# Row sums and wide roots for eight RMS norms of a two-model transformer kernel

## The chip, the cores and the metric

The kernel runs on one core of one Trainium2 chip, in one launch. The metric is device time in microseconds. Engines are named as the profile does: PE is TensorE (PEld its weight loads), DVE is VectorE, ACT is ScalarE, POOL is GpSimd, SP issues the DMAs.

## The reference, cut to what matters

256 tokens of width 1024 go through six layers in float32. Four layers are an attention of some kind, a squared-ReLU MLP of 4096 hidden units and a gate; two more layers hold a SwiGLU unit of 2816, a mixer and a second SwiGLU unit. Ahead of each of the four MLPs and the four gated units stands an RMS norm:

```python
def rmsnorm(x, g):
    y = x * lax.rsqrt(jnp.mean(x * x, axis=-1, keepdims=True) + 1e-6)
    return y * g
...
y = sqrelu_mlp(rmsnorm(x, g[2]), mlp_w1[i], mlp_w2[i])         # square(relu(h @ w1)) @ w2
...
h = h + 0.5 * swiglu(rms_norm(h, ln_ffn1[l]), w13[l], w2[l])   # (silu(gate) * up) @ w2
```

The factor of a token is one number, the same for all 1024 features. So a product with the weights can be made of x * g, and the factor applied to what comes out.

## The kernel before, in words

**Layout.** x is held turned, `xT`: 128 partitions are features of one of eight chunks, and the 256 tokens lie along the free axis. Products are made in three parts: each float32 operand is split into a rounded high half and a low half, and high x high, high x low and low x high are added in PSUM. Weights come as strips of 128x2048 elements through a ring of four slots: SP loads a strip (`raw`), ScalarE rounds it (`act_hi`, L447, writes `wh`), VectorE subtracts (`dve_lo`, L457, writes `wl`), TensorE reads both. ScalarE may round strip n+4 only when TensorE has read strip n. Each engine's order is written out by hand, function by function (`pe_mlp`, `act_mlp`, `dve_mlp`, and the same for `glu`), with semaphores between them.

**The norm.** `act_scaled` and `dve_scaled` write x * g as high and low halves; ScalarE squares two chunks at a time (L638), and POOL adds the squares chunk by chunk (L614). Ahead of an MLP VectorE makes the last two additions (L626, L628), ahead of a gated unit POOL makes them (L619). What is left is `sqs[:, 0, :]`, 128 partitions x 256 tokens, still to be summed over the partitions.

Then, at each of the eight sites:
- `pe_added_sums` (L634): two fp32 products with a column of ones give the sum of each token on its own partition, 128x2 (bank 7). The profile shows four instructions, since an fp32 product is two.
- `act_std` (L642): ScalarE takes the square root of the mean, 128x2.
- `dve_rstd` (L654): VectorE takes the reciprocal, 128x2, `r2`.
- `pe_spread` (L602): two fp32 products of `r2`, repeated over 128 columns, with the identity put the factor of token t at column t on all partitions, 128x256 in bank 7. TensorE makes them in the middle of the next strip's product (`pe_wide`, L516 and L520), through its `between` argument.
- `dve_spread` (L649): VectorE copies them into `st`, 128x256.

**MLP.** `pe_pair` makes hidden strips 0 and 1 into banks 0 and 1, then come the sums, strip 2 with the spread inside it, and the first down product (`pe_down_rows`, L474 to L476), which wants the hidden rows of strip 0. `dve_mlp` takes the reciprocal, splits one strip, copies the spread factors, multiplies ReLU by `st` for strips 0 and 1 (L929, out of PSUM); ScalarE squares (L913) and rounds; VectorE squares (L940) and writes the low half (L942, `s_hl`), for which the first down product waits.

**Gated unit.** `pe_pair` makes the gate and the up part of strip 0 into banks 0 and 1, then come the sums, and `h(1)`: the gate of strip 1 into bank 2, with the spread inside, and its up part into bank 0, which waits until VectorE has taken both parts of strip 0 out of PSUM (L1168 and L1171, each multiplied by `st`). `dve_glu` takes the reciprocal, splits one strip, copies the spread factors and makes those two. `act_glu` takes the root, then rounds two strips. In the last gated unit of the kernel `pe_x_rows` (L1049) also turns x back to rows for the output, the last quarter of it right behind the spread, and ScalarE copies it (L1055) between its roundings.

```python
def dve_glu(E):
    dve_rstd(E)
    dve_lo(E)
    dve_spread(E, 7)
```

Of the kernel before, what the change touches and what calls it, by code (L numbers as in the profile page):

```python
# [13 lines left out]
ACT = mybir.ActivationFunctionType  # L14
# [3 lines left out]
D = 1024  # L18
S = 256
NT = S // P  # L20
DC = D // P
# [117 lines left out]
def build(nc, d, out, stop=None):  # L139
    ctx = ExitStack()  # L140
    with ctx:
# [14 lines left out]
        ones = sb("ones", [P, P])  # L156
# [4 lines left out]
        st = sb("st", [P, S])  # L161
        sm = sb("sm", [P, 652])
        ps = ctx.enter_context(nc.psum_tensor("ps", [P, 8, 512], F32))
# [434 lines left out]
        def pe_spread(E, b, s):  # L598

            E.eng.wait_ge(s_rt, E.next(s_rt))  # L600
            for q in range(NT):
                last = nc.tensor.matmul(ps[:, b, q * P:(q + 1) * P], r2[:, q:q + 1].to_broadcast([P, P]), ident[:, :], start=True, stop=True)  # L602
            last.then_inc(s, E.adds(s))
# [26 lines left out]
        def pe_added_sums(E, b, s=s_qv):  # L630

            E.eng.wait_ge(s, E.next(s))
            for q in range(NT):
                last = nc.tensor.matmul(ps[:, b, S + q:S + q + 1], sqs[:, 0, q * P:(q + 1) * P], ones[:, 0:1], start=q == 0, stop=q == 1)  # L634
            last.then_inc(s_ss, E.adds(s_ss))

        def act_square(E, pair, src, s=s_sq):
            nc.scalar.activation(sq[:, 2 * pair:2 * pair + 2, :], src, ACT.Square).then_inc(s, E.adds(s))  # L638

        def act_std(E, nch, b):  # L640
            E.eng.wait_ge(s_ss, E.next(s_ss))
            nc.scalar.activation(std, ps[:, b, S:S + 2], ACT.Sqrt, scale=1.0 / (nch * P), bias=epsc).then_inc(s_std, E.adds(s_std))  # L642
# [9 lines left out]
        def dve_rstd(E):  # L652
            E.eng.wait_ge(s_std, E.next(s_std))
            nc.vector.reciprocal(r2, std).then_inc(s_rt, E.adds(s_rt))  # L654
# [221 lines left out]
        def pe_mlp(E):  # L876

            back, hs0 = E.n.get(s_hr, 0), E.n.get(s_hs, 0)

            def h(u, between=None):  # L880
                if u == 3:
                    E.eng.wait_ge(s_hr, back + 2)
                if u >= 4:
                    E.eng.wait_ge(s_hs, hs0 + u - 3)
                pe_wide(E, 2 - 2 * (u % 2), s_md, between, 3)

            def spread():
                pe_spread(E, 7, s_rs)
            E.eng.wait_ge(s_pth, E.next(s_pth))
            E.eng.wait_ge(s_ptl, E.next(s_ptl))  # L890
            pe_embed(E, s_emb)
            pe_pair(E, 0, s_md, lambda k: pe_rows_later(E, k))
            pe_added_sums(E, 7)
            E.eng.wait_ge(s_emv, E.next(s_emv))
            h(2, spread)
            E.eng.wait_ge(s_st, E.next(s_st))
            for u in range(N_MLP):
                pe_down_rows(E, u, N_MLP, s_mm, 3)
                if u + 3 < N_MLP:
                    h(u + 3)  # L900
            E.skip(s_hh, N_MLP)
            E.skip(s_hr, N_MLP)
            E.skip(s_hs, N_MLP - 2)

        def act_mlp(E):

            act_std(E, DC, 7)
            act_hi(E)
            act_hi(E)
            E.skip(s_rs)  # L910
            for u in range(N_MLP):
                E.eng.wait_ge(s_hr, E.next(s_hr))
                nc.scalar.activation(hh[:, u % 3], rr[:, u % 2], ACT.Square).then_inc(s_hh, E.adds(s_hh))  # L913
                if u >= 2:
                    act_hi(E)
                if u >= 2 and u < N_MLP - 1:
                    act_hi(E)
                if u == N_MLP - 1:
                    act_hi(E)
                    act_hi(E)  # L920

        def dve_mlp(E):

            dve_rstd(E)
            dve_lo(E)
            dve_spread(E, 7)

            def relu(u):
                nc.vector.scalar_tensor_tensor(out=rr[:, u % 2], in0=bank(u) if u < 2 else rr[:, u % 2], scalar=0.0, in1=st[:, :].unsqueeze(1).to_broadcast([P, 2, S]),  # L929
                                               op0=ALU.max, op1=ALU.mult).then_inc(s_hr, E.adds(s_hr))  # L930
            for u in range(2):
                E.eng.wait_ge(s_md, E.next(s_md))
                relu(u)
            for u in range(N_MLP):
                if u >= 2:
                    dve_halves(E, 2 - 2 * (u % 2), rr[:, u % 2])
                    relu(u)
                    dve_lo(E)
                E.eng.wait_ge(s_hh, E.next(s_hh))
                nc.vector.tensor_tensor(rr[:, u % 2], rr[:, u % 2], rr[:, u % 2], ALU.mult).then_inc(s_d, E.adds(s_d))  # L940
                E.eng.wait_ge(s_d, E.sofar(s_d))
                nc.vector.tensor_tensor(hl[:, u % 3], rr[:, u % 2], hh[:, u % 3].bitcast(F32), ALU.subtract).then_inc(s_hl, E.adds(s_hl))  # L942
                if u < N_MLP - 1:
                    dve_lo(E)
                else:
                    dve_lo(E)
                    dve_lo(E)
# [123 lines left out]
        def pe_glu(E, s_up, final=False, high=True):  # L1071

            base, tgs, hs0 = E.n.get(s_hr, 0), E.n.get(s_tg, 0), E.n.get(s_hs, 0)

            def h(u, between=None):
                if u >= 2:
                    E.eng.wait_ge(s_hs, hs0 + 2 * u - 3)
                pe_wide(E, 2, s_md, between)
                if u >= 2:
                    E.eng.wait_ge(s_hs, hs0 + 2 * u - 2)  # L1080
                else:
                    E.eng.wait_ge(s_tg, tgs + 1)
                    E.eng.wait_ge(s_hr, base + 1)
                pe_wide(E, 0, s_md)

            def spread():
                pe_spread(E, 7, s_rs)
                if final:
                    pe_x_rows(E, 3)
            pe_pair(E, 0, s_md, high=high)  # L1090
            pe_added_sums(E, 7, s_qr)
            if final:
                for i in range(3):
                    pe_x_rows(E, i)
            h(1, spread)
            E.eng.wait_ge(s_st, E.next(s_st))
            if final:
                E.eng.wait_ge(s_xt, 4)
            for u in range(N_GLU):
                pe_down_rows(E, u, N_GLU, s_up, glu=True)  # L1100
                if u + 2 < N_GLU:
                    h(u + 2)
            E.skip(s_hr, N_GLU)
            E.skip(s_tg, N_GLU)
            E.skip(s_hs, 2 * N_GLU - 2)
            if final:
                return
            E.eng.wait_ge(s_ywa, E.next(s_ywa, 2))
            for b in range(4):
                if b == 2:  # L1110
                    E.eng.wait_ge(s_ywd, E.next(s_ywd, 2))
                for c in (2 * b, 2 * b + 1):
                    for q in range(NT):
                        o = ps[:, b, (c % 2) * S + q * P:(c % 2) * S + (q + 1) * P]
                        last = nc.tensor.transpose(o, orow[:, q, c * P:(c + 1) * P], ident[:, :])
                last.then_inc(s_yt, E.adds(s_yt))

        def act_glu(E, final=False):

            act_std(E, DC, 7)  # L1120
            act_hi(E)
            if final:
                for i in range(3):
                    act_x_rows(E, i)
            act_hi(E)
            if final:
                act_x_rows(E, 3)
            E.skip(s_rs)
            for u in range(N_GLU):
                if u:  # L1130
                    act_hi(E)
                E.eng.wait_ge(s_tg, E.next(s_tg))
                nc.scalar.activation(tg[:, u % 2], gr[:, u % 2], ACT.Tanh, scale=0.5).then_inc(s_hh, E.adds(s_hh))
                if u:
                    act_hi(E)
                E.eng.wait_ge(s_u, E.next(s_u))
                nc.scalar.activation(hh[:, u % 4], gr[:, u % 2], ACT.Copy).then_inc(s_hh, E.adds(s_hh))
                if u:
                    act_hi(E)

            if final:
                return
            for q in range(NT):
                E.eng.wait_ge(s_dn, E.next(s_dn))
                nc.scalar.activation(orow[:, q, 0:512], ps[:, 4 + 2 * q, :], ACT.Copy).then_inc(s_ywa, E.adds(s_ywa))
                E.skip(s_dn)
# [7 lines left out]

        def dve_glu(E):

            dve_rstd(E)
            dve_lo(E)
            dve_spread(E, 7)
            rstd = st[:, :].unsqueeze(1).to_broadcast([P, 2, S])  # L1160
            for u in range(N_GLU):
                g, t = gr[:, u % 2], tg[:, u % 2]
# [2469 lines left out]
```

## Time and profile before

| | us |
|---|---|
| median of 3 runs | 2923.14 (2921.84 to 2924.23) |
| span of the profiled execution | 2922.5 |
| TensorE busy, weight loads busy | 2894.0, 2608.8 |
| VectorE busy | 2134.7 |
| ScalarE busy | 1532.3 |
| GpSimd busy | 60.9 |

The page gives no time for the profiled execution beside its span, first to last instruction; the median of the timed runs lies 0.64 us above that span. The mean granted TensorE clock over the span is 0.992 of full speed. Matmuls are pipelined, so a matmul's duration is longer than the distance to the next one's start: distances between starts say how long the stream is held, durations say when a result is there. In a timeline row the columns are the start (us from the span's start), the time, engine, line, operation, the tiles written and read, shapes, and how many instructions are merged.

### The profile page before, as it was taken

The page shows a single profiled execution, that of the slowest core. Times are in us where ns is not written, and L with a number is a line of the kernel's source. Part 1 is how long each engine was busy: PE and PEld are TensorE (multiplying, and loading weights), DVE is VectorE, ACT ScalarE, POOL GpSimd, SP SyncE. Part 2 cuts the span into 40 slices and gives each one's busy share as a digit, 9 for nine tenths or more (in the row PEclk, how much of TensorE's full clock was granted, in tenths as well). Part 3 has the DMA queues.
Part 4 walks back from the last instruction along what each step waited for, and adds up shares of the span by engine and source line. Part 5 has one row for each costly group of instructions (what it writes and reads, how often), then busy time and mean ns, then how long its engine had stood idle before and what let it go on. Part 6 is the DMA issues. An engine that isn't in the chain of part 4 may idle for free.

```text
span 2922.5 us, 44430 instructions
## 1 busy us (share of the span) xinstructions
PE 2894.0 (99%) x18670; PEld 2608.8 (89%) x18670; DVE 2134.7 (73%) x2548; ACT 1532.3 (52%) x2087; POOL 60.9 (2%) x55
## 2 busy tenths in 40 slices
PE   9999999999999999999999999999999999999999
PEld 8888988888998899888988989998888898999988
DVE  5777776776757776776877886658778779765776
ACT  6644565544654456644544854644454466465543
POOL 0000001000000000000100000000000000000000
PEclk9999999999999999999999999999999999999999
DMA  7456441564535553565564544536546554453553
GB/s 243 141 173 202 152 156 60 173 202 152 173 127 196 187 173 127 172 202 180 188 193 158 174 134 153 150 116 202 187 166 208 179 157 142 148 141 124 188 191 112
DMA packets 383192, 482.47 MB, mean 165 GB/s; under 512 B 33201, under 2 KB 330335, under 8 KB 382992
## 3 DMA queue, kind: packets, MB, share of 16 engines
q1 hardware_dynamic: 381832, 477.22, 50.2%
q8 instruction: 148, 2.42, 0.3%
q0 software_dynamic: 560, 2.13, 0.2%
q14 instruction: 52, 0.43, 0.0%
q10 hardware_dynamic: 600, 0.27, 0.0%
HBM read 478.47 MB, written 1.08 MB: 164 GB/s over the span
## 4 chain that ended last, share of the span: by engine, by line
PE 90%; DVE 5%; ACT 3%; issue 1%; POOL 0%; DMA 0%; ACTq 0%; DVEq 0%
PE ps L474 18%; PE ps L476 17%; PE ps L475 17%; PE ps L516 17%; PE ps L520 9%; DVE wl L457 2%; PE ps L1500 1%; ACT wh L447 1%; PE ps L2603 1%; PE ps L863 1%; PE ps L864 1%; PE ps L867 1%; ACT ar L1354 1%; PE ps L787 1%; PE ps L1287 0%
## 5 line engine op out<-in xcount | busy, mean ns | idle before, releaser
L457 DVE TENSOR_TENSOR wl<-raw,wh 128x2048 fp32r<-128x2048 f32 (+1 forms) x462 | 1035.6, 2246 | 339.4 <-ACT wh L447 339.2
L447 ACT ACTIVATE wh<-raw 128x2048 fp32r<-128x2048 f32 (+1 forms) x462 | 859.7, 1874 | 433.4 <-PE ps L516 213.8
L516 PE MATMUL ps<-ahl,wh 128*128 128x512 f32 x2176 | 562.0, 393 | 0.1
L474 PE MATMUL ps<-ahl,wh 128*128 128x256 f32 x1848 | 533.1, 288 | 1.2 <-DVE ahl L715 0.7
L476 PE MATMUL ps<-ahl,wl 128*128 128x256 f32 x1848 | 524.4, 284 | 0.0
L475 PE MATMUL ps<-ahl,wh 128*128 128x256 f32 x1848 | 524.3, 284 | 0.0
L516 PEld LDWEIGHTS ps<-ahl,wh 128*128 128x128 f32 x2176 | 390.5, 189 | 69.3 <-issue 1.3
L474 PEld LDWEIGHTS ps<-ahl,wh 128*128 128x128 f32 x1848 | 355.8, 193 | 8.7 <-issue 5.4
L475 PEld LDWEIGHTS ps<-ahl,wh 128*128 128x128 f32 x1848 | 356.1, 193 | 0.3 <-issue 0.2
L476 PEld LDWEIGHTS ps<-ahl,wl 128*128 128x128 f32 x1848 | 355.7, 192 | 0.0
L474 PE MATMUL ps<-wh,ar_r 128*128 128x512 f32 (+1 forms) x856 | 330.3, 386 | 1.4 <-ACT ar L3205 1.4
L476 PE MATMUL ps<-wh,ar_r 128*128 128x512 f32 (+1 forms) x856 | 329.6, 385 | 0.0
L475 PE MATMUL ps<-wl,ar_r 128*128 128x512 f32 (+1 forms) x856 | 329.5, 385 | 0.0
L520 PEld LDWEIGHTS ps<-ahl,wl 128*128 128x128 f32 x2176 | 297.0, 190 | 21.4
L520 PE MATMUL ps<-ahl,wl 128*128 128x256 f32 x2176 | 304.3, 282 | 0.0
L913 ACT ACTIVATE ar_r<-ar 128x512 fp32r<-128x512 f32 x64 | 40.2, 631 | 346.8 <-DVE ar L929 346.8
L474 PEld LDWEIGHTS ps<-wh,ar_r 128*128 128x128 f32 (+1 forms) x856 | 158.9, 186 | 34.7 <-ACT ar L3205 1.8
L476 PEld LDWEIGHTS ps<-wh,ar_r 128*128 128x128 f32 (+1 forms) x856 | 158.9, 186 | 32.5
L475 PEld LDWEIGHTS ps<-wl,ar_r 128*128 128x128 f32 (+1 forms) x856 | 158.9, 186 | 32.2
L474 PE MATMUL ps<-wh,ahl 128*128 128x512 f32 (+2 forms) x496 | 172.4, 348 | 0.5 <-ACT ar L2200 0.3
L476 PE MATMUL ps<-wh,ahl 128*128 128x512 f32 (+2 forms) x496 | 168.7, 340 | 0.0
L475 PE MATMUL ps<-wl,ahl 128*128 128x512 f32 (+2 forms) x496 | 168.7, 340 | 0.0
(439 smaller groups left out, 4003.3 us busy)
## 6 DMA issues: line engine op xcount, KB each, us to landing
raw<-in_ffn_w SPq DMA_DIRECT2D x264, 512.0 KB, 4.4
raw<-in_mlp_w SPq DMA_DIRECT2D x256, 512.0 KB, 4.5
raw<-in_w_in SPq DMA_DIRECT2D x124, 512.0 KB, 4.6
raw<-in_da_w_in SPq DMA_DIRECT2D x48, 512.0 KB, 5.4
raw<-in_ple_gate_w SPq DMA_DIRECT2D x32, 512.0 KB, 4.3
raw<-in_w_ssd_out SPq DMA_DIRECT2D x32, 512.0 KB, 4.2
raw<-in_fox_w_in SPq DMA_DIRECT2D x24, 512.0 KB, 4.7
raw<-in_nsa_w_in SPq DMA_DIRECT2D x20, 512.0 KB, 4.8
```

The lines of the kernel that those rows point to most:

```text
L447: nc.scalar.activation(wh[:, slot, 0:sizes[n]], raw[:, slot, 0:sizes[n]], ACT.Copy).then_inc(s_hi, E.adds(s_hi))
L457: nc.vector.tensor_tensor(wl[:, slot, 0:sizes[n]], raw[:, slot, 0:sizes[n]], wh[:, slot, 0:sizes[n]].bitcast(F32), ALU.subtract).then_inc( ...
L474: nc.tensor.matmul(o, wa, xa, start=start, stop=False)
L475: nc.tensor.matmul(o, wa, xb, start=False, stop=False)
L476: return nc.tensor.matmul(o, wb, xa, start=False, stop=stop)
L516: last = nc.tensor.matmul(o, a[:, k, c], ahl[:, k].rearrange("p a t -> p (a t)"), start=k == 0, stop=k == DC - 1)
L520: nc.tensor.matmul(o[:, 0:S], b[:, k, c], ah[:, k], start=False, stop=False)
L787: last = nc.tensor.transpose(o, orow[:, q, c * P:(c + 1) * P], ident[:, :])
L863: nc.tensor.matmul(o, hh[:, u % ring, k, t], a[:, k, w], start=u == 0 and k == 0, stop=False)
L864: nc.tensor.matmul(o, hh[:, u % ring, k, t], b[:, k, w], start=False, stop=False)
L867: last = nc.tensor.matmul(o, hl[:, u % ring, k, t], a[:, k, w], start=False, stop=u == n - 1 and k == 1)
L913: nc.scalar.activation(hh[:, u % 3], rr[:, u % 2], ACT.Square).then_inc(s_hh, E.adds(s_hh))
```

## The change

At the eight sites the two products for the sums, the 128x2 root, the 128x2 reciprocal, the spread and the copy go. In their place one fp32 product of a 128x128 matrix of ones with `sqs[:, 0, :]` puts each token's sum at its column on all partitions (bank 7, 256 columns). ScalarE takes the root of these 128x256 into `st`, and VectorE the reciprocal of `st` in place. On VectorE the strip's split now comes ahead of the wait for the root, and the reciprocal behind it. Attention norms and the mixers' norms keep the old form.

```diff
--- before.py
+++ after.py
@@ -634,6 +634,21 @@
                 last = nc.tensor.matmul(ps[:, b, S + q:S + q + 1], sqs[:, 0, q * P:(q + 1) * P], ones[:, 0:1], start=q == 0, stop=q == 1)
             last.then_inc(s_ss, E.adds(s_ss))
 
+        def pe_row_of_sums(E, b, s=s_qv):
+
+
+            E.eng.wait_ge(s, E.next(s))
+            nc.tensor.matmul(ps[:, b, 0:S], ones[:, :], sqs[:, 0, :], start=True, stop=True).then_inc(s_ss, E.adds(s_ss))
+
+        def act_row_of_roots(E, b):
+            E.eng.wait_ge(s_ss, E.next(s_ss))
+            nc.scalar.activation(st[:, :], ps[:, b, 0:S], ACT.Sqrt, scale=1.0 / D, bias=epsc).then_inc(s_std, E.adds(s_std))
+
+        def dve_row_of_roots(E):
+            E.eng.wait_ge(s_std, E.next(s_std))
+            nc.vector.reciprocal(st[:, :], st[:, :]).then_inc(s_st, E.adds(s_st))
+            E.eng.wait_ge(s_st, E.sofar(s_st))
+
         def act_square(E, pair, src, s=s_sq):
             nc.scalar.activation(sq[:, 2 * pair:2 * pair + 2, :], src, ACT.Square).then_inc(s, E.adds(s))
 
@@ -884,15 +899,13 @@
                     E.eng.wait_ge(s_hs, hs0 + u - 3)
                 pe_wide(E, 2 - 2 * (u % 2), s_md, between, 3)
 
-            def spread():
-                pe_spread(E, 7, s_rs)
             E.eng.wait_ge(s_pth, E.next(s_pth))
             E.eng.wait_ge(s_ptl, E.next(s_ptl))
             pe_embed(E, s_emb)
             pe_pair(E, 0, s_md, lambda k: pe_rows_later(E, k))
-            pe_added_sums(E, 7)
+            pe_row_of_sums(E, 7)
             E.eng.wait_ge(s_emv, E.next(s_emv))
-            h(2, spread)
+            h(2)
             E.eng.wait_ge(s_st, E.next(s_st))
             for u in range(N_MLP):
                 pe_down_rows(E, u, N_MLP, s_mm, 3)
@@ -904,10 +917,9 @@
 
         def act_mlp(E):
 
-            act_std(E, DC, 7)
+            act_row_of_roots(E, 7)
             act_hi(E)
             act_hi(E)
-            E.skip(s_rs)
             for u in range(N_MLP):
                 E.eng.wait_ge(s_hr, E.next(s_hr))
                 nc.scalar.activation(hh[:, u % 3], rr[:, u % 2], ACT.Square).then_inc(s_hh, E.adds(s_hh))
@@ -921,9 +933,8 @@
 
         def dve_mlp(E):
 
-            dve_rstd(E)
             dve_lo(E)
-            dve_spread(E, 7)
+            dve_row_of_roots(E)
 
             def relu(u):
                 nc.vector.scalar_tensor_tensor(out=rr[:, u % 2], in0=bank(u) if u < 2 else rr[:, u % 2], scalar=0.0, in1=st[:, :].unsqueeze(1).to_broadcast([P, 2, S]),
@@ -1083,16 +1094,14 @@
                     E.eng.wait_ge(s_hr, base + 1)
                 pe_wide(E, 0, s_md)
 
-            def spread():
-                pe_spread(E, 7, s_rs)
-                if final:
-                    pe_x_rows(E, 3)
+            def last_rows():
+                pe_x_rows(E, 3)
             pe_pair(E, 0, s_md, high=high)
-            pe_added_sums(E, 7, s_qr)
+            pe_row_of_sums(E, 7, s_qr)
             if final:
                 for i in range(3):
                     pe_x_rows(E, i)
-            h(1, spread)
+            h(1, last_rows if final else None)
             E.eng.wait_ge(s_st, E.next(s_st))
             if final:
                 E.eng.wait_ge(s_xt, 4)
@@ -1117,7 +1126,7 @@
 
         def act_glu(E, final=False):
 
-            act_std(E, DC, 7)
+            act_row_of_roots(E, 7)
             act_hi(E)
             if final:
                 for i in range(3):
@@ -1125,7 +1134,6 @@
             act_hi(E)
             if final:
                 act_x_rows(E, 3)
-            E.skip(s_rs)
             for u in range(N_GLU):
                 if u:
                     act_hi(E)
@@ -1154,9 +1162,8 @@
 
         def dve_glu(E):
 
-            dve_rstd(E)
             dve_lo(E)
-            dve_spread(E, 7)
+            dve_row_of_roots(E)
             rstd = st[:, :].unsqueeze(1).to_broadcast([P, 2, S])
             for u in range(N_GLU):
                 g, t = gr[:, u % 2], tg[:, u % 2]
```

## Rows read from the trace of the kernel before

**Rows 1.** The page's first part: busy time, share of the span, instructions of each engine

```profile
PE 2894.0 (99%) x18670; PEld 2608.8 (89%) x18670; DVE 2134.7 (73%) x2548; ACT 1532.3 (52%) x2087; POOL 60.9 (2%) x55
```

**Rows 2.** Timeline of VectorE, MLP site of layer 0 (start us, us, engine, line)

```profile
155.45 2.29 DVE L457 TENSOR_TENSOR wl<-raw,wh 128x2048 fp32r<-128x2048 f32 x1
...
158.49 2.27 DVE L457 TENSOR_TENSOR wl<-raw,wh 128x2048 fp32r<-128x2048 f32 x1
160.68 0.42 DVE L649 COPY st<-ps 128x256 f32<-128x256 f32 x1
161.13 1.29 DVE L929 SCALAR_TENSOR_TENSOR ar<-ps,st 128x512 f32<-128x512 f32 x2
...
163.25 0.69 DVE L942 TENSOR_TENSOR ar_r<-ar,ar_r 128x512 fp32r<-128x512 f32 x1
```

**Rows 3.** Timeline of TensorE, the same site

```profile
157.57 0.50 PE L634 MATMUL ps<-ones,ar 128*128 128x1 f32 x4
157.93 1.17 PE L516 MATMUL ps<-ahl,wh 128*128 128x512 f32 x4
...
159.41 0.60 PE L602 MATMUL ps<-ident,sm 128*128 128x128 f32 x4
159.77 0.72 PE L520 MATMUL ps<-ahl,wl 128*128 128x256 f32 x4
...
164.05 0.47 PE L474 MATMUL ps<-wh,ar_r 128*128 128x512 f32 x1
```

**Rows 4.** Timeline of VectorE, second gated unit, in brackets idle time and its releaser

```profile
1992.90 2.29 DVE L457 TENSOR_TENSOR wl<-raw,wh 128x2048 fp32r<-128x2048 f32 x1 [1.64 <-ACT wh L447]
1995.11 0.42 DVE L649 COPY st<-ps 128x256 f32<-128x256 f32 x1
...
1996.17 0.68 DVE L1171 TENSOR_TENSOR ar<-ps,st 128x512 f32<-128x512 f32 x1
```

**Rows 5.** Timeline of TensorE's weight loads, the same unit

```profile
1996.92 0.76 PEld L516 LDWEIGHTS ps<-ahl,wh 128*128 128x128 f32 x4 [0.44 <-issue]
```

**Rows 6.** Fp32 products: TensorE's groups by form, then one pair in the timeline

```profile
L3035 PE MATMUL ps<-ar 128*128 128x256 f32 x32 | 8.2, 380 | 0.0
L2638 PE MATMUL ps<-ar 128*128 128x512 f32 x16 | 8.2, 592 | 0.0
...
1694.02 1.02 PE L2638 MATMUL ps<-ar 128*128 128x512 f32 x2
```

**Rows 7.** ScalarE's groups by form (busy us, mean ns, idle us before)

```profile
L1243 ACT ACTIVATE ar<-ps,sm 128x256 f32<-128x256 f32 x24 | 10.0, 469 | 8.5 <-PE ps L476 8.5
L642 ACT ACTIVATE sm<-ps,sm 128x2 f32<-128x2 f32 x14 | 3.7, 263 | 36.7 <-PE ps L634 34.8 <-PE ps L593 1.9
```

**Rows 8.** VectorE's groups by form, reciprocals of two widths

```profile
L654 DVE RECIPROCAL sm<-sm 128x2 f32<-128x2 f32 x14 | 2.3, 166 | 27.4 <-ACT sm L642 27.4
L2360 DVE RECIPROCAL ar<-ar 128x240 f32<-128x240 f32 x1 | 1.7, 1652 | 0.0
```

**Rows 9.** Timeline of ScalarE, MLP site of layer 0

```profile
155.21 1.91 ACT L447 ACTIVATE wh<-raw 128x2048 fp32r<-128x2048 f32 x1
...
161.88 1.20 ACT L913 ACTIVATE ar_r<-ar 128x512 fp32r<-128x512 f32 x2
```

**Rows 10.** Last gated unit, timelines of VectorE and TensorE

```profile
2750.90 0.68 DVE L1171 TENSOR_TENSOR ar<-ps,st 128x512 f32<-128x512 f32 x1
2752.26 2.00 PE L516 MATMUL ps<-ahl,wh 128*128 128x512 f32 x8
```

**Rows 11.** ScalarE's groups by form, the rounding of weight strips

```profile
L447 ACT ACTIVATE wh<-raw 128x2048 fp32r<-128x2048 f32 x444 | 842.5, 1911 | 422.9 <-PE ps L516 213.8 <-PE ps L476 191.5 <-issue 12.5
```

**Rows 12.** Busy time by stretch: length, PE, PEld, DVE, ACT, POOL, PEclk, DMA, GB/s

```profile
425.00:428.00 3.00, 0.18 (x2) 0.18 (x4) 2.93 (x5) 2.57 (x10) 0.00 (x0) 1.00 0.56 225
428.00:430.00 2.00, 2.00 (x14) 1.49 (x14) 1.49 (x4) 1.57 (x1) 0.00 (x0) 0.68 0.41 131
430.00:432.00 2.00, 2.00 (x22) 1.74 (x21) 1.00 (x2) 1.74 (x6) 0.00 (x0) 0.50 0.00 0
...
490.00:494.00 4.00, 2.54 (x23) 2.06 (x20) 3.02 (x6) 2.69 (x12) 0.73 (x1) 1.00 0.00 0
```

## The prediction

> **What bounds the kernel now.** I read the page first: TensorE is busy 2894.0 us of 2922.5, 99% [rows 1]. Next the waits of TensorE, longest first: no entry is more than a few microseconds in the whole span. So a change of a few hundred nanoseconds counts only where TensorE stands still for it, eight times over. Which those places are is read from the timelines of VectorE, ScalarE and TensorE around the eight norms touched: four ahead of MLPs, four ahead of gated units. The four MLP sites show one pattern, and so do three of the four gated units; one of each kind stands here, and the last gated unit by itself.
>
> At the MLP site at 158 us VectorE splits a weight strip from 155.45, waits for the root, takes the 128x2 reciprocal, splits the next strip from 158.49, copies the spread root from 160.68 and starts the relu products at 161.13; the low half that the first down product wants is written by 163.25 + 0.69 = 163.94 [rows 2]. TensorE starts that product at 164.05, 0.11 later [rows 3]. TensorE arrives at this moment, and VectorE is done at this moment: there is no slack.
>
> At the gated unit at 1990 us VectorE has nothing to do until ScalarE, behind the root, has rounded a strip; 1.64 us of that idle time are put down to the rounding [rows 4]. It splits that strip from 1992.90, copies until 1995.11 + 0.42 = 1995.53, and its second product out of PSUM ends at 1996.17 + 0.68 = 1996.85 [rows 4]. TensorE cannot refill those banks before; its weight load goes out at 1996.92 after 0.44 us without one [rows 5]. VectorE is already the bound here.
>
> **What goes from TensorE.** At each site four instructions of the sums, which hold the stream from 157.57 to 157.93, 0.36 us, and four of the spread, also 0.36 (159.41 to 159.77) [rows 3]. **What comes**: one product of 256 columns, two instructions. One such fp32 instruction lasts 0.380 us; two of 512 columns end 1.02 us after the start, with 0.592 for one, so they follow each other by 0.43, and at 256 columns by half, 0.215 [rows 6]. They hold the stream 0.43 us and end 0.215 + 0.38 = 0.595 after their start, against 0.50 now [rows 3]. TensorE has 0.72 - 0.43 = 0.29 us less per site, 2.3 us in all; the sums come 0.095 later. Bounds of that lateness: 0 (like the old sums) and 0.52 (like the 512-column pair, 1.02 - 0.50).
>
> **The root** grows from 2 to 256 columns. Now 0.263 us; the nearest row, an activation of 128x256 out of PSUM with a per-partition operand, takes 0.469 [rows 7]. I take 0.47, 0.21 more, and keep 0.26 as the lower end. The roundings behind it on ScalarE thus start 0.095 + 0.21 = 0.30 us later. No table load is added: the function stays the same.
>
> **The reciprocal** grows too, and takes the place of the small one and of the copy. 128x2 costs 0.166 us, 128x240 costs 1.652 [rows 8]: (1652 - 166)/238 = 6.24 ns an element, so 256 cost 1.75 us. The floor is the 240 row itself, 1.65; proportion alone gives 1.76. VectorE loses 0.17 + 0.42 and gains 1.75.
> By the Trainium skill ("VectorE: DVE Perf Modes", section "First, the fixed hardware budget") Reciprocal is an iterative divide with a repeat count of 8. Read as 8 cycles an element at the 0.96 GHz that the page "Trainium Kernel Development and Optimization" (section "NeuronCore Architecture") gives, that is an estimate of 2.13 us, and the sum below would be 2.7 us higher. The 240-column row speaks against it, and I keep 1.75.
>
> **MLP sites.** The split no longer stands behind the root. The strip it wants is rounded by 155.21 + 1.91 = 157.12 [rows 9], and the split before it began at 155.45; a split is followed 2.19 later (158.49 to 160.68) [rows 2]. So it goes from 157.64 and the reciprocal from 159.83. The root is there by then: 157.57 + 0.595 + 0.04 + 0.47, about 158.7. The reciprocal ends at 161.58, the relu starts at 161.62 instead of 161.13: **0.49 later**. ScalarE squares from 161.88 now [rows 9], as soon as the first relu is written at about 161.8; its roundings, 0.30 later, free it at 162.2, before that relu is written, at 162.3. So the whole 0.49 reaches the low half (164.43) and TensorE (164.54). TensorE alone would have been there 0.29 sooner; it waits instead. Four sites: 1.96 us. What hides the rest: VectorE gains 1.16 us of work here, and the idle wait for the root that the split now fills (some 0.67 us) covers the larger half.
>
> **Gated units.** The order is split, then reciprocal, and the split waits for ScalarE's rounding, which moves by 0.30. Split from 1993.20, reciprocal from 1995.41 (2.21 behind it, as the copy is now), end at 1997.16 against the copy's 1995.53: **1.63 later**. What is queued behind it on VectorE is exactly the pair of products that frees the banks; they end at 1998.48, and TensorE's load goes out at 1998.55, not 1996.92. It would have been there 0.29 sooner than now, so it stands still some 2.3 us between weight loads. Three sites: 4.89 us. At the last gated unit transposes of x lie between, and TensorE reaches the refill on its cadence, the fifth of eight from 2752.26, about 2753.18, while VectorE is done at 2751.58 [rows 10]. With 1.63 more that is 2753.21, the product starts 0.18 later at 2753.39: 0.2 us.
>
> The later gates of these stages (splits, halves, hidden rows) have room: the MLP's next split ends at 166.15 for a strip that TensorE reaches at 169.60 in the same timelines, so 0.5 us more there costs nothing. SP's and POOL's queues are not moved past; POOL's last addition still precedes the gated units' sums.
>
> **Sum:** 1.96 + 4.89 + 0.2 = 7.05 us, 2922.5 to 2929.55 for the profiled span. The median of the runs shown is 2923.14, 0.64 above it: **2930.2 us**. The unknown costs taken at their ends (sums 0 or 0.52 later, reciprocal 1.65 or 1.76, root 0.26 or 0.47; the first and the last count in three sites, the reciprocal in seven) move it by about -1.6 and +1.4: 2928.6 to 2931.6.
>
> **Rivals.**
> (1) *Soaked up: not slower.* TensorE's lateness is swallowed where it later waits for something that keeps its own time, the weight strips: if a strip came after TensorE reached it, being late would be free and the 2.3 us of TensorE work would be pure gain, 2923.1 - 2.3 = 2920.8. It decides once a strip's split ends later than TensorE's arrival by as much as the site is late, 0.5 to 1.6 us. Against it: the rounding of strips stands behind 422.9 us of idle time of ScalarE, 405 of them put down to TensorE [rows 11], so strips wait for TensorE and not the reverse. Partial soaking gives 2923 to 2929. 10%: 4% whole, 6% partial.
> (2) *The clock falls.* A longer stand at the gated units may cost more than itself. In this trace TensorE worked 0.18 of the 3.00 us from 425, and then its granted clock was 0.68 and 0.50 (level 1.2 GHz) in the next two stretches of 2 us; after idle time of 1.46 us in the four from 490 it was 1.00 throughout [rows 12]. My 2.3 us, of which some 2.0 shows as idle, lies between. Price: 2 x 0.32 + 2 x 0.50 = 1.64 us a site, three sites 4.9 us, 2935.1. The Trainium skill ("TensorE: Matmul & The Clock Gate", section "What's actually happening") has the half rate as the default that activity lifts; the row at 428 agrees, and no row here shows a stand of this length. 14%, since the stretches on both sides are dense.
> (3) *Forecast*, 76%: 2928 to 2932.5.
>
> **Chances.** A difference of 0.2%, 5.85 us, is about what a measurement of this kernel tells from none; the mark lies at 2929.0, inside my forecast's lower part: I put 13 of its 76 below. Slower: 63 + 14 = 77%. Same: 13 + 6 = 19%. Faster: 4%. The range takes in the forecast, the partly soaked cases down to 2926.5 and the clock on all three sites: 2926.5 to 2935.5.
>
> **What would show it.** Right: a 128x256 reciprocal of about 1.75 us in eight places; TensorE's first down product of an MLP some 0.5 us behind its cadence; a stand of about 2 us in front of the refill in three gated units and nearly none in the fourth; the sums' two instructions done within 0.6 us. Wrong, if the reciprocal runs at the copy's rate (0.42), if TensorE does not stand in the gated units, if the granted clock is 0.5 behind them, or if later waits of TensorE shrink by what the sites lost.

## The result and the profile after

The changed kernel is slower: its median is 2936.72 us (seven runs, 2933.34 to 2939.38) against 2926.30 (seven runs, 2921.84 to 2930.73), a ratio of 1.0035 with an interval of 1.0024 to 1.0046, that is 10.2 us (7.0 to 13.5) on the kernel before. Forecast were 7.05 us more and a median of 2930.2, and the range ended at 2935.5. So the direction was right and the time lay outside the range. The profiled run took 2939.38 us, its span 2937.6.

The parts are where they were expected. The page's first part, then the new groups by form (busy us, mean ns, idle before), of the changed kernel:

```profile
PE 2899.3 (99%) x18622; PEld 2611.0 (89%) x18622; DVE 2145.1 (73%) x2540; ACT 1533.8 (52%) x2087; POOL 61.0 (2%) x55
...
L649 DVE RECIPROCAL st<-st 128x256 f32<-128x256 f32 x8 | 14.0, 1745 | 0.0
...
L645 ACT ACTIVATE st<-ps,sm 128x256 f32<-128x256 f32 x8 | 3.8, 474 | 23.1 <-PE ps L641 23.1
...
L641 PE MATMUL ps<-ar,ones 128*128 128x256 f32 x16 | 4.9, 386 | 0.3 <-POOL ar L619 0.3
```

VectorE is busy 10.4 us longer than before [rows 1]; 8 x (1.745 - 0.17 - 0.42) = 9.2 of them are the exchange itself. The reciprocal was priced at 1.75, the root at 0.47, an instruction of the product at 0.38.

The MLP site of layer 0 after the change, VectorE, then TensorE, from the timelines:

```profile
155.21 4.49 DVE L457 TENSOR_TENSOR wl<-raw,wh 128x2048 fp32r<-128x2048 f32 x2
159.62 1.74 DVE L649 RECIPROCAL st<-st 128x256 f32<-128x256 f32 x1
161.40 1.29 DVE L940 SCALAR_TENSOR_TENSOR ar<-ps,st 128x512 f32<-128x512 f32 x2
...
163.51 0.69 DVE L953 TENSOR_TENSOR ar_r<-ar,ar_r 128x512 fp32r<-128x512 f32 x1
...
157.32 0.60 PE L641 MATMUL ps<-ar,ones 128*128 128x256 f32 x2
...
162.41 1.09 PE L516 MATMUL ps<-ahl,wh 128*128 128x512 f32 x4
164.30 0.47 PE L474 MATMUL ps<-wh,ar_r 128*128 128x512 f32 x1 [0.80 <-issue]
```

The span's starts differ, so distances from the sums are compared. The first down product starts 164.30 - 157.32 = 6.98 us after the sums; it was 164.05 - 157.57 = 6.48 [rows 3]. The two splits now run without a gap, the reciprocal stands behind them, and TensorE, whose last product of the strip starts its four instructions at 162.41, stands 0.80 us.

The gated unit that the prediction read, VectorE, ScalarE, TensorE and its weight loads:

```profile
2001.67 2.29 DVE L457 TENSOR_TENSOR wl<-raw,wh 128x2048 fp32r<-128x2048 f32 x1 [5.89 <-ACT wh L447]
2003.88 1.74 DVE L649 RECIPROCAL st<-st 128x256 f32<-128x256 f32 x1
...
2006.27 0.68 DVE L1178 TENSOR_TENSOR ar<-ps,st 128x512 f32<-128x512 f32 x1
...
1999.36 0.47 ACT L645 ACTIVATE st<-ps,sm 128x256 f32<-128x256 f32 x1 [4.89 <-PE ps L641]
1999.74 1.90 ACT L447 ACTIVATE wh<-raw 128x2048 fp32r<-128x2048 f32 x1
...
1998.73 0.60 PE L641 MATMUL ps<-ar,ones 128*128 128x256 f32 x2
...
2007.05 1.16 PE L516 MATMUL ps<-ahl,wh 128*128 128x512 f32 x4 [2.14 <-DVE ar L1175]
...
2012.73 0.39 PE L878 MATMUL ps<-wh,ar_r 128*128 128x512 f32 x1
...
2007.02 0.76 PEld L516 LDWEIGHTS ps<-ahl,wh 128*128 128x128 f32 x4 [2.55 <-DVE ar L1175]
```

VectorE is idle 5.89 us, splits, and only then takes the reciprocal. The pair out of PSUM ends at 2006.27 + 0.68 = 2006.95, the load goes out 0.07 behind it (1996.85 and 1996.92 before [rows 4, 5]). From the sums to the refill it is 8.32 us; before, the same product started 6.69 us after its sums. The first gated unit shows 8.43 against 6.79, the third 8.33 against 6.69, the last 8.32 against 8.20. **Summed over the sites: 4 x 0.50 + 1.64 + 1.63 + 1.64 + 0.12 = 7.0 us**, forecast 7.05. In the waits of TensorE the three stands now head the list:

```profile
PE ps L516 <- DVE ar L1175: 6.4, 3, 2.1
PE ps L474 <- issue: 3.2, 4, 0.8
```

What is left is the difference between 7.0 and 10.2 us, and within this profile between 7.0 and 15.1 (2937.6 - 2922.5). The mean granted clock is 0.990, against 0.992 before. The clock records of the two traces, added up, have 61 us at the low level (granted 0.50, 1.2 GHz) against 44 before; at half rate the 17 us more cost 8.5 us, an estimate, and 8.1 are left over in this profile. But the clock is 1.00 behind the gated units here. It is lower elsewhere, in places that the change does not touch, above all in the second layer's attention (length, PE, PEld, DVE, ACT, POOL, clock, DMA share, GB/s; the kernel before first, then the changed one):

```profile
420.00:440.00 20.00, 16.54 (x138) 14.95 (x138) 17.59 (x30) 10.82 (x25) 0.00 (x0) 0.91 0.35 117
...
420.00:440.00 20.00, 16.53 (x101) 14.16 (x101) 16.37 (x29) 8.58 (x20) 0.00 (x0) 0.66 0.34 119
```

### The profile page after: what moved, and what is told of

The parts are those of the page before. It is cut to its first block, busy times and chain, and to the rows that moved or that the text cites. A ratio compares the mean times of both kernels' runs of the same rounds, so it can differ in the third digit from the quotient of the medians.

```text
span 2937.6 us, 44326 instructions
## 1 busy us (share of the span) xinstructions
PE 2899.3 (99%) x18622; PEld 2611.0 (89%) x18622; DVE 2145.1 (73%) x2540; ACT 1533.8 (52%) x2087; POOL 61.0 (2%) x55
## 3 DMA queue, kind: packets, MB, share of 16 engines
q0 software_dynamic: 560, 2.13, 0.2%
## 4 chain that ended last, share of the span: by engine, by line
PE 89%; DVE 6%; ACT 3%; issue 1%; DMA 1%; POOL 0%; SPq 0%; ACTq 0%; DVEq 0%; POOLq 0%
PE ps L474 17%; PE ps L475 17%; PE ps L476 17%; PE ps L516 17%; PE ps L520 9%; DVE wl L457 2%; ACT wh L447 1%; PE ps L1507 1%; PE ps L2610 1%; PE ps L878 1%; PE ps L879 1%; PE ps L882 1%; ACT ar L1361 1%; PE ps L802 1%; PE ps L1294 0%
## 5 line engine op out<-in xcount | busy, mean ns | idle before, releaser
L516 PE MATMUL ps<-ahl,wh 128*128 128x512 f32 x2176 | 562.4, 393 | 6.8 <-DVE ar L1175 6.4
L516 PEld LDWEIGHTS ps<-ahl,wh 128*128 128x128 f32 x2176 | 390.7, 189 | 76.9 <-DVE ar L1175 8.4
L520 PEld LDWEIGHTS ps<-ahl,wl 128*128 128x128 f32 x2176 | 296.8, 190 | 21.3
```

The lines of the kernel that those rows point to most:

```text
L516: last = nc.tensor.matmul(o, a[:, k, c], ahl[:, k].rearrange("p a t -> p (a t)"), start=k == 0, stop=k == DC - 1)
L520: nc.tensor.matmul(o[:, 0:S], b[:, k, c], ah[:, k], start=False, stop=False)
```

## The experiments

Theory A: the sites cost 7.0 us by themselves, through VectorE's chain, and the rest is the granted clock. Theory B: the change makes the clock fall more everywhere. Rivals C and D put the 7.0 us elsewhere: all at the MLPs, or in ScalarE's wide root. "Above" is always against runs of the kernel before that were made beside the run, by the ratio of the two. "The sums" are the product of ones, "the refill" is the first product into the banks that VectorE frees, and a distance is the time between two starts.

**The changed kernel again** (no edit).

> The changed kernel once more, beside the kernel before. Theory A (the eight sites cost 7.0 us, four times 0.50 at the MLPs, three times 1.64 and once 0.12 at the gated units; the rest of the 10.4 us between the medians is the granted clock falling at other places, which varies from run to run): the median lies 5 to 9 us above that of the kernel before, runs of either kernel spread over several us, and in the trace the first down product of an MLP starts 6.98 us after the sums and the refill of a gated unit 8.32 us after them, at a granted clock of 1.00 around all eight. Theory B (the change itself makes the clock fall more): the median stays 10 us or more above, and the time at half clock is again 15 us or more above that in the trace of before (45 us).

Measured: 2935.71 us, ratio 1.0035 (1.0022 to 1.0047), 10.2 us above. Distances 6.98 (or 6.97) and 8.32 (8.43 in the first unit), as in the first profile. But the granted clock was not 1.00 at the gated units, so that part of theory A fell. Both signs of theory B came true as well: 10.2 us is above 10, and 61 us at the low level are again 17 more than before. Busy time by stretch (length, PE, PEld, DVE, ACT, POOL, clock, DMA) behind the first, second and third of them, and the second unit's product:

```profile
1436.10:1440.20 4.10, 4.10 (x16) 3.59 (x16) 3.37 (x4) 2.43 (x2) 0.00 (x0) 0.59 0.32 110
...
2006.80:2010.20 3.40, 3.37 (x12) 3.01 (x13) 2.64 (x4) 1.92 (x2) 0.00 (x0) 0.51 0.39 135
2198.00:2201.40 3.40, 3.40 (x14) 3.01 (x13) 2.71 (x3) 2.43 (x2) 0.00 (x0) 0.50 0.08 28
...
2006.83 2.04 PE L516 MATMUL ps<-ahl,wh 128*128 128x512 f32 x4 [2.14 <-DVE ar L1175]
...
2014.06 0.39 PE L878 MATMUL ps<-wh,ar_r 128*128 128x512 f32 x1
```

The stand is the same 2.14 us as in the first profile, where the stretch behind it reads

```profile
2007.10:2010.50 3.40, 3.40 (x19) 2.97 (x20) 2.67 (x4) 2.00 (x2) 0.00 (x0) 1.00 0.37 130
```

From the refill to the down product it is now 14.06 - 6.83 = 7.23 us, against 12.73 - 7.05 = 5.68: the level of 1.2 GHz costs 1.55 us at this unit. Theory A2 takes the place of A: 7.0 us at the sites, and in part of the runs up to three falls of 1.55 behind the stands. Theory B is not out by this run. The runs of the kernel before beside it, 29 of them, spread from 2921.57 us (mean granted clock 0.994) to 2936.77 (0.988): from its fastest to its slowest run an unchanged kernel moves by more than the change moves the median, in step with its clock.

**New form ahead of the MLPs only.** In `pe_glu`, `act_glu` and `dve_glu` the old text stands; for `dve_glu`:

```diff
+            dve_rstd(E)
             dve_lo(E)
-            dve_row_of_roots(E)
+            dve_spread(E, 7)
```

> New form ahead of the MLPs, old form ahead of the gated units. Theory A: 2.0 us above the kernel before; 6.98 us from the sums to the first down product, 6.68 us (as before) from the sums to the refill in the gated units, no wait of TensorE for VectorE there. Theory B (clock): near the kernel before, or above it by more than 2 us, without any pattern by site. Rival C (the MLP sites have no slack and lose everything, the gated units nothing): 7 us above.

Measured: 2926.06 us, ratio 0.9997 (0.9987 to 1.0008), between 3.8 us below and 2.3 above. Distances 6.98 (6.97) at the MLPs, 6.69 at the second and third gated unit, and no stand there. The 2.0 us are in the interval and cannot be told from none; rival C is out.

**New form ahead of the gated units only** (the same edit, in `pe_mlp`, `act_mlp` and `dve_mlp`).

> Old form ahead of the MLPs, new form ahead of the gated units. Theory A: 3 x 1.64 + 0.12 = 5.0 us above the kernel before; 6.48 us from the sums to the first down product of an MLP, 8.32 us from the sums to the refill of a gated unit, TensorE waiting some 2.1 us for VectorE in three of them. Rival C: equal to the kernel before. Theory B: if the stand of 2.1 us lowers the clock, 0.50 behind the refill in some gated unit, and 1.6 us more there.

Measured: 2930.56 us, ratio 1.0022 (1.0013 to 1.0031), 6.4 us above (3.8 to 9.1). Distances 6.48 (6.49 once) and 8.32 (8.43), three stands of 2.1 us, 6.4 in all. The gated units carry most of the change. In this profile the clock did not fall behind them.

**Reciprocal ahead of the split** in the gated units of the changed kernel:

```diff
-            dve_lo(E)
             dve_row_of_roots(E)
+            dve_lo(E)
```

> The changed kernel, but in the gated units VectorE takes the reciprocal ahead of the strip's split instead of behind it. Theory A (what costs in the gated units is that the wide reciprocal stands behind a split that itself waits for ScalarE): the reciprocal ends 2.85 us after the start of the sums, while VectorE would wait for the rounding anyway, the pair out of PSUM ends at about 6.5 us, the refill starts 6.6 us after the sums (8.32 in the changed kernel, 6.68 before), and the kernel is 1.5 us above the kernel before: 2.0 for the MLPs, some 0.5 us gained at the gated units. Rival D (the wide root on ScalarE and the later rounding are what costs, not the reciprocal): the refill stays 8 us or more after the sums.

Measured: 2925.09 us, ratio 1.0007 (0.9995 to 1.0019). The refill starts 6.61 us after the sums in the second and third unit, 6.71 in the first, 7.78 in the last. VectorE and TensorE in the second:

```profile
1993.06 1.75 DVE L649 RECIPROCAL st<-st 128x256 f32<-128x256 f32 x1 [4.09 <-ACT st L645]
1994.93 2.29 DVE L457 TENSOR_TENSOR wl<-raw,wh 128x2048 fp32r<-128x2048 f32 x1
...
1991.91 0.60 PE L641 MATMUL ps<-ar,ones 128*128 128x256 f32 x2
...
1998.52 1.17 PE L516 MATMUL ps<-ahl,wh 128*128 128x512 f32 x4 [0.43 <-issue]
```

The same reciprocal, root and rounding, in another order, and 1.71 us of the 8.32 are gone: the place behind the split was the cost, and rival D is out for the gated units. By the sites the kernel is 4 x 0.50 - 3 x 0.08 - 0.42 = 1.3 us above the one before; the ratio allows that.

**Stand filled**: eight products of 512 columns that nobody reads, into a bank that is free there, while TensorE waits in the gated units (not in the last):

```diff
                 else:
+                    for _ in range(0 if final else 8):
+                        nc.tensor.matmul(ps[:, 5, :], ahl[:, 0, 0, 0:P], ahl[:, 0].rearrange("p a t -> p (a t)"), start=True, stop=True)
                     E.eng.wait_ge(s_tg, tgs + 1)
```

> The changed kernel, with eight products whose result nobody reads where TensorE stands in the three gated units with a stand. Theory A2 (the sites cost 7.0 us by themselves, and in the runs where the stand of 2.1 us falls badly the clock goes to half behind each of the three, 1.5 us each): the refill still starts 8.3 us after the sums, the granted clock is 1.00 behind all three in every profile, and the median comes down from the changed kernel's (about 10.5 us above the kernel before) by the clock's share, 1 to 3.5 us, to 7 to 9.5 us above. If the remaining difference has nothing to do with the clock at the gated units, the median stays 10 us or more above; if the fillers hold TensorE longer than the stand, the refill starts later than 8.4 us.

Measured: 2929.55 us, ratio 1.0017 (1.0009 to 1.0026), 5.0 us above (2.6 to 7.6). The refill keeps its 8.32 us; the timeline around the second unit, and the stretches before and behind the refill:

```profile
2000.14 1.98 PE L1094 MATMUL ps<-ahl 128*128 128x512 f32 x8
2002.45 1.15 PE L516 MATMUL ps<-ahl,wh 128*128 128x512 f32 x4 [0.33 <-issue]
...
1999.00:2002.40 3.40, 3.12 (x16) 2.29 (x14) 3.31 (x4) 1.76 (x2) 0.00 (x0) 1.00 0.55 164
2002.40:2005.80 3.40, 3.35 (x19) 2.96 (x20) 2.62 (x4) 1.92 (x3) 0.00 (x0) 1.00 0.42 145
```

More work, the same moment of refill, and a time some 6 us below the changed kernel's, which had run on another chip (5.0 above the kernel before against 10.2). That is more than the three falls (4.65 us) and more than I expected, so both were run once more on one chip.

**Changed and filled, on one chip** (no further edit).

> The changed kernel a third time, on the same chip as the filled one beside it. Theory A2 (7.0 us at the sites, and a clock that goes to half behind the three gated units in part of the runs, 1.5 us each): refill 8.3 us after the sums, and the median 2 to 6 us above that of the filled kernel. If the clock at the gated units has no part in it, the two medians agree within 1.5 us.

> The filled kernel again, beside the changed one. Theory A2: granted clock 1.00 behind all three gated units once more, and a median 5 to 9 us above the kernel before, 2 to 6 us below the changed kernel's. Otherwise: as far above the kernel before as the changed kernel is.

Measured: changed 2937.99 us, ratio 1.0038 (1.0025 to 1.0051); filled 2931.76, ratio 1.0014 (1.0002 to 1.0025). The difference of the medians, 6.2 us, repeats; it lies just above the 2 to 6 expected. The filled kernel's clock was 1.00 behind all three units again; in the changed kernel's third profile it fell behind the first unit and not behind the other two. The stretches behind the first two:

```profile
1435.60:1439.00 3.40, 3.40 (x12) 3.01 (x13) 2.67 (x4) 1.95 (x2) 0.00 (x0) 0.50 0.43 144
2009.50:2012.90 3.40, 3.40 (x19) 2.96 (x20) 2.67 (x4) 2.03 (x2) 0.00 (x0) 1.00 0.40 139
```

So of nine stands in three profiles of the changed kernel four were followed by the low level (and none of the three in the profile with the new form at the gated units only). The filled kernel stands 4.1 us above the kernel before (0.6 to 7.3); both of its intervals hold the sites' 7.0, near their upper ends.

How much of this is the clock can be read from all runs, since each has its span and its mean granted clock on record. If TensorE bounds the kernel throughout, span x (1 - clock) is what the low level took, an estimate. The means over all runs of the three kernels that have a clock on record:

| kernel | runs | span, us | lost to the clock | left |
|---|---|---|---|---|
| before | 79 | 2924.41 | 24.47 | 2899.94 |
| changed | 22 | 2935.45 | 28.16 | 2907.29 |
| filled | 24 | 2929.14 | 21.97 | 2907.17 |

Without the clock's share the changed and the filled kernel are equal, 7.4 and 7.2 us above the kernel before: the sites' 7.0. So by this estimate both what the changed kernel shows above 7.0 and its whole distance to the filled one are granted clock. That the stands at the gated units make the difference is shown only in part. The three profiles of the changed kernel have 61 us each at the low level, and of these none, some 10 and some 3 lie behind the stands. Kernels without such a stand differ from the one before as much: 21.3 us are lost with the new form ahead of the MLPs only (25.2 in the kernel before beside it) and 26.0 in the version for both at the end (23.8). So theory B, a change that moves the clock in other places, is not excluded.

**Reciprocal made twice**:

```diff
+            nc.vector.reciprocal(sqs[:, 1, :], st[:, :])
             nc.vector.reciprocal(st[:, :], st[:, :]).then_inc(s_st, E.adds(s_st))
```

> The changed kernel with the wide reciprocal made twice, the first into a tile that is free. Theory A: every site moves by one reciprocal, since VectorE's chain alone sets the moment: 6.98 + 1.75 = 8.7 us from the sums to the first down product of an MLP, 8.32 + 1.75 = 10.1 us to the refill of a gated unit (the last one 9.9 to 10.1), together 14 us on the changed kernel; the stands, 2.5 us at the MLPs and 3.9 us at the gated units, make the granted clock fall behind the gated units in every profile, 1.5 us each, and behind some MLPs: 18 to 25 us above the changed kernel. Rival D (root and rounding are what costs): less than 7 us above the changed kernel.

Measured: 2954.11 us (four runs), ratio 1.0100 (1.0087 to 1.0114), 16 to 18 us above the three medians of the changed kernel, at the lower end of the 18 to 25 expected or below it. Distances 8.59 at all MLPs, 9.94 at the gated units (10.04 in the first, 9.93 in the last): 1.61 or 1.62 more everywhere, since the second reciprocal follows the first by 1.66 us and not by 1.75. Every site moves by what VectorE's chain has grown. The two reciprocals of one site, the waits of TensorE, and the clock behind the first MLP site and the second gated unit:

```profile
159.80 1.74 DVE L649 RECIPROCAL ar<-st 128x256 f32<-128x256 f32 x1
161.46 1.69 DVE L650 RECIPROCAL st<-st 128x256 f32<-128x256 f32 x1
...
PE ps L516 <- DVE ar L1176: 13.2, 4, 3.8
PE ps L474 <- issue: 9.6, 4, 2.4
...
166.10:169.50 3.40, 3.40 (x10) 2.65 (x11) 3.37 (x4) 0.00 (x0) 0.00 (x0) 0.67 0.04 8
...
2017.30:2020.70 3.40, 3.40 (x13) 2.92 (x13) 2.70 (x3) 2.43 (x2) 0.00 (x0) 0.50 0.00 0
```

The clock fell behind the three units with the stand of 3.8 us, not behind the last with its 1.99 us, and behind three of the four MLP sites. The sites give 8 x 1.61 = 12.9 us. By the estimate above the four runs lose 34.0 us to the clock, 5.8 more than the changed kernel; together 18.7, against 17.8 between the means. In the profiled run the six falls at the sites are matched by fewer elsewhere: 59 us at the low level in all.

**No reciprocal** (the factor is set to 0.1, so the norm is left out of the result):

```diff
-            nc.vector.reciprocal(st[:, :], st[:, :]).then_inc(s_st, E.adds(s_st))
+            nc.vector.tensor_scalar(st[:, :], st[:, :], 0.0, 0.1, ALU.mult, ALU.add).then_inc(s_st, E.adds(s_st))
```

> The changed kernel with a cheap multiply and add (128x256, about 0.34 us) in place of the reciprocal; it leaves the reciprocal out and sets the factor to 0.1. Theory A: the first down product of an MLP starts at TensorE's own pace, about 6.2 us after the sums (6.48 before, 6.98 in the changed kernel); the refill in a gated unit 6.9 us after (8.32), since the later rounding of 0.3 us is left; in all 0.5 us below the kernel before. Rival D: the refill stays near 8 us.

Measured: 2929.41 us, ratio 1.0013 (1.0005 to 1.0022), 3.8 us above the kernel before where I expected 0.5 below. The gated units came as expected: 6.87 (6.97 in the first), 7.78 in the last. The MLPs did not: 6.78 instead of 6.2. VectorE and ScalarE at the first MLP site:

```profile
160.45 1.29 DVE L940 SCALAR_TENSOR_TENSOR ar<-ps,st 128x512 f32<-128x512 f32 x2
163.10 0.69 DVE L951 TENSOR_TENSOR ar<-ar 128x512 f32<-128x512 f32 x1 [1.37 <-ACT ar_r L925]
...
158.85 3.70 ACT L447 ACTIVATE wh<-raw 128x2048 fp32r<-128x2048 f32 x2
162.46 1.13 ACT L925 ACTIVATE ar_r<-ar 128x512 fp32r<-128x512 f32 x2
```

The ReLU products are done by about 161.7, but ScalarE squares only behind its two roundings, which the wider root has moved by some 0.3. So with the reciprocal free the MLP site still loses 6.78 - 6.48 = 0.30: rival D holds there for 0.30 of the 0.50, as the next gate right behind the first. The sites sum to 4 x 0.30 + 3 x 0.18 - 0.42 = 1.3 us, just below the interval (1.5 to 6.4); by the estimate above the clock took 2.0 us more than from the kernel before beside it, and 1.7 are left.

**A version for both**: old form ahead of the MLPs, in the gated units the reciprocal first and the split behind the pair.

```diff
-            dve_lo(E)
             dve_row_of_roots(E)
...
                     nc.vector.tensor_tensor(v, bank(1), rstd, ALU.mult).then_inc(s_hr, E.adds(s_hr))
+                    dve_lo(E)
```

> Old form ahead of the MLPs; in the gated units the new form with the reciprocal first and the strip's split behind the two products out of PSUM. Theory A: VectorE frees the banks 4.2 us after the sums, so TensorE refills at its own pace, about 6.1 us after them in the first three units (6.68 before) and 7.9 in the last (8.20 before), no stand; the first down products are not late. In all 2.0 us below the kernel before, which the median can hardly tell. If the split is missed behind the pair, the first down product of the gated units is late instead and the gain is gone.

Measured: 2923.61 us, ratio 0.9995 (0.9986 to 1.0003). The refill starts at TensorE's own pace, 6.02 us after the sums (6.15 in the first unit, 7.78 in the last):

```profile
1991.32 1.75 DVE L649 RECIPROCAL st<-st 128x256 f32<-128x256 f32 x1 [4.10 <-ACT st L645]
...
1993.72 0.68 DVE L1181 TENSOR_TENSOR ar<-ps,st 128x512 f32<-128x512 f32 x1
1994.32 2.28 DVE L457 TENSOR_TENSOR wl<-raw,wh 128x2048 fp32r<-128x2048 f32 x1
...
1995.27 2.00 PE L516 MATMUL ps<-ahl,wh 128*128 128x512 f32 x8
...
2001.79 0.39 PE L878 MATMUL ps<-wh,ar_r 128*128 128x512 f32 x1
```

Eight products in 2.00 us from 1995.27, no stand; the split is done by 1996.6, five us ahead of the down product at 2001.79. The sites gain 0.64 + 2 x 0.67 + 0.42 = 2.4 us. It is faster than the changed kernel by some 12 us, and in time it cannot be told from the kernel before.

## Why the prediction was right in the parts and wrong in the time

- *No slack at the sites* held: at the MLPs VectorE's 0.49 us reached TensorE as 0.50. In the last gated unit the change itself used up the slack of 1.6 us that was read there. After that one more reciprocal moved all eight by the same 1.61 us.
- *The prices* held: reciprocal 1.745 (1.75), root 0.474 (0.47), sums 0.386 each (0.38). The estimate of 2.13 us from the Trainium skill ("VectorE: DVE Perf Modes", section "First, the fixed hardware budget") does not hold as I read it: 1.745 us for 256 columns measured. What TensorE saves, a number outside the sum, was taken too small: at the first MLP site the fifth L516 product starts 2.29 us after the sums instead of 2.76, 0.47 less and not 0.29. It gained nothing, since TensorE waits there.
- *MLP sites, 1.96 us*: 2.0. That the roundings free ScalarE at 162.2, just before the ReLU at 162.3, was right and closer than I took it for: the run without a reciprocal shows them as the next gate at 0.30.
- *Gated units, 4.89 + 0.2 us*: 4.91 + 0.12. The order "split, then reciprocal" was the reason; turning it round removed 1.7 us a unit.
- *The clock falls, 14%* is the step that failed. The price was right, 1.55 us a fall against 1.64. But the sum had the clock at nothing, and the rival had it at the three gated units alone, all or none, and rare, "since the stretches on both sides are dense". In the profiles of the changed kernel four of nine stands of 2.14 us were followed by 1.2 GHz: 2.1 us a run on average, at most 4.65. In all, by the estimate from the runs' clocks, the low level took 3.7 us more from the changed kernel than from the one before (28.16 against 24.47). What of it does not lie behind the stands lies at places that the change does not touch, and why is not shown. Filling the stands took the median down 6.2 us, again more than the three falls. By the Trainium skill ("TensorE: Matmul & The Clock Gate", section "What's actually happening") the clock follows how busy TensorE has been, and the filled runs agree: granted clock 1.00 behind all six filled stands.
- *"The median of the runs shown is 2923.14"* as the base failed too. It was a median of three; with seven it is 2926.30, and 29 runs of the same kernel spread over 15 us at mean clocks of 0.988 to 0.994. The 0.64 us between that median and the span mixed two executions: every run with both on record lies 1.8 us above its own span. The range took its width from the sum's bounds and the rivals alone, with nothing for the spread. Of the 6.5 us between 2930.2 and 2936.72, the base is 3.2, and the rest is what the kernel shows above the sites' 7.0. Part of that split is luck: with the median of the 79 other runs of the kernel before, 2925.0, it is 1.9 and 4.6. Either error alone would have left the median inside the range.
- *Soaked up* did not happen: none of TensorE's longer waits elsewhere is more than 0.6 us shorter than before, and without the clock's share the spans are 7.4 us apart, no less than the sites' 7.0.

What stays open: what decides in one run whether a stand of 2 us is followed by the low level, and why the clock's share differs between kernels at places that no edit touches. The filled kernel's distance to the changed one, 6.2 us where three falls cost 4.65, is part of that.

## What to carry to other kernels

A per-token factor that is spread by TensorE costs VectorE a tiny reciprocal and a copy; taken on all partitions it costs a wide reciprocal, 1.75 us for 256 columns here, and it then has to be put where the engine is idle anyway: ahead of the split that waits for ScalarE, not behind it. Where an engine that bounds the kernel is kept standing, look at the granted clock behind the stand, and put its price times its chance into the sum. And take the base and the range from the spread of the runs, not from three of them; where the granted clock varies from run to run, compare distances inside the traces as well.

## What was not expected of the hardware

The same stand of 2.14 us was followed by a granted clock of 0.50 in all three units of one profile, in one unit of another and in none of a third; a stand of 3.8 us was followed by it in all three units of one profile, a stand of 0.80 us in none of twelve. An unchanged kernel that runs TensorE at 99% spread from 2921.57 to 2936.77 us, in step with its mean granted clock. And two reciprocals back to back start 1.66 us apart though one alone lasts 1.745.
